# Residual additions of two norms moved from VectorE to GpSimd in a two-layer decoder step

### What is the reference?

```python
mix = concat(o_h, o_a, o_g) @ w_out
h = h + rms_norm(mix, norm_post_mix)                 # mix norm
u = square(relu(rms_norm(h, norm_pre_mlp) @ w_up))
h = h + rms_norm(u @ w_down, norm_post_mlp)          # down norm
h = h + sigmoid(h @ w_ple_gate) * (p_i @ w_ple)
```

### What does the change do?

The addition of the scaled `Y` to `H` is taken out of VectorE's two loops and issued by GpSimd, with the same waits and semaphores: the mix additions ahead of its cache copies of this part, the down additions behind them. VectorE keeps the scalings, accumulations and remainders.

```diff
                 @block.gpsimd
                 def _(pool):
+                    def add_residual(k, n, ready):
+                        pool.wait_ge(y_normed, n + 1)
+                        nc.gpsimd.tensor_tensor(H[:, k], H[:, k], Y[:, k], ALU.add).then_inc(ready, 1)
+
+                    for k in range(KT):
+                        add_residual(k, k, h_mix)
                     for b in range(2, DEC_BATCH):
                         pool.wait_ge(lin_mm, Q[f"up{5 * (b - 2)}"] + 1)
                         copy_cache(pool, b)
+                    for k in range(KT):
+                        add_residual(k, KT + k, h_down)
...
-                    def add_residual(k, n, ready):
-                        dve.wait_ge(y_normed, n + 1)
-                        tt_(H[:, k], H[:, k], Y[:, k], ALU.add).then_inc(ready, 1)
-
-
                     for k in range(KT + 2):
                         if k < KT:
                             normed(k, W_MIX)
-                        if 1 <= k <= KT:
-                            add_residual(k - 1, k - 1, h_mix)
                         if k >= 4:
                             accumulate(k - 3, sq_h, acc_h)
...
                     for k in range(KT + 2):
                         if k < KT:
                             normed(k, W_DOWN)
-                        if 1 <= k <= KT:
-                            add_residual(k - 1, KT + k - 1, h_down)
                         if k >= 2:
                             dve.wait_ge(x_hi, 3 * KT + k - 1)
                             remainder(XL[:, k - 2], H[:, k - 2], XH[:, k - 2], x_split)
```

### What does the profiler show before the change?

How to read it: one execution, slowest core, us unless ns; L and a number is a source line. 1 busy time by engine, 2 the same in 40 slices (tenths; PEclk the granted TensorE clock), 3 DMA queues, 4 the chain that set the end, 5 groups by cost and what they waited for, 6 DMA issues and landing times. The chain is left out here.

```text
span 2095.7 us, 35698 instructions
## 1 busy us (share of the span) xinstructions
PE 1924.8 (92%) x15744; PEld 1721.2 (82%) x15744; DVE 850.7 (41%) x1267; ACT 636.2 (30%) x937; POOL 72.9 (3%) x88
## 2 busy tenths in 40 slices
PE   5999998888799999997979999988797999999977
PEld 4977876558699999997968768765596999999967
DVE  5322445433632433335444133455427323333353
ACT  4321112444432322232344111125534222222232
POOL 0002002000000000000000020020000000000000
PEclk9985897999899999998989859969998999999989
DMA  7321404862282736251152231068514638255312
GB/s 275 111 91 42 133 1 155 294 241 81 74 300 88 275 127 209 101 183 61 54 182 80 84 122 50 2 217 311 182 60 154 238 103 303 86 201 171 120 46 95
DMA packets 71521, 298.74 MB, mean 143 GB/s; under 512 B 5696, under 2 KB 27968, under 8 KB 69696
## 3 DMA queue, kind: packets, MB, share of 16 engines
q1 hardware_dynamic: 63936, 196.11, 26.7%
q0 software_dynamic: 7424, 100.27, 13.7%
HBM read 288.11 MB, written 108.53 MB: 189 GB/s over the span
## 5 line engine op out<-in xcount | busy, mean ns | idle before, releaser
L1410 PE MATMUL pair<-x_hi_part,w_hi_part 128*128 128x288 f32 x1536 | 464.3, 302 | 47.2 <-DVE x_lo_part L1585 47.1
L1411 PE MATMUL pair<-x_lo_part,w_hi_part 128*128 128x288 f32 x1536 | 458.6, 299 | 0.0
L1412 PE MATMUL pair<-x_hi_part,w_lo_part 128*128 128x288 f32 x1536 | 456.8, 297 | 0.0
L1410 PEld LDWEIGHTS pair<-x_hi_part,w_hi_part 128*128 128x128 f32 x1536 | 292.7, 191 | 57.8 <-issue 41.2
L1410 PE MATMUL pair<-u_hi_part,w_hi_part 128*128 128x288 f32 x1024 | 303.1, 296 | 0.0
L1411 PE MATMUL pair<-u_lo_part,w_hi_part 128*128 128x288 f32 x1024 | 302.1, 295 | 0.0
L1412 PE MATMUL pair<-u_hi_part,w_lo_part 128*128 128x288 f32 x1024 | 301.1, 294 | 0.0
L1412 PEld LDWEIGHTS pair<-x_hi_part,w_lo_part 128*128 128x128 f32 x1536 | 294.5, 192 | 0.0
L1411 PEld LDWEIGHTS pair<-x_lo_part,w_hi_part 128*128 128x128 f32 x1536 | 293.9, 191 | 0.0
L1585 DVE TENSOR_TENSOR w_lo_part<-raw,w_hi_part 128x1024 fp32r<-128x1024 f32 x160 | 196.0, 1225 | 166.8 <-ACT w_hi_part L1478 166.8
L1478 ACT ACTIVATE w_hi_part<-raw 128x1024 fp32r<-128x1024 f32 x160 | 168.8, 1055 | 241.6 <-PE pair L1412 241.6
(11 more groups left out here) (209 smaller groups left out, 2613.6 us busy)
## 6 DMA issues: line engine op xcount, KB each, us to landing
raw<-w_units SPq DMA_DIRECT2D x202, 512.0 KB, 3.5
ck_out<-ck POOLq DMA_DIRECT2D x16, 3060.0 KB, 14.4
cv_out<-cv POOLq DMA_DIRECT2D x16, 3060.0 KB, 23.1
arena<-ck SPq DMA_DIRECT2D x8, 1920.0 KB, 8.0
more<-ck SPq DMA_DIRECT2D x8, 1920.0 KB, 11.1
arena<-cv SPq DMA_DIRECT2D x8, 1920.0 KB, 13.3
tail<-cv SPq DMA_DIRECT2D x8, 1920.0 KB, 10.1
raw<-w_first SPq DMA_DIRECT2D x12, 512.0 KB, 4.9
```

The costliest lines, as they stand in the source:

```text
L1410: nc.tensor.matmul(out, wh[:, cols], xh[:, k, t], start=n == 0, stop=False)
L1411: nc.tensor.matmul(out, wh[:, cols], xl[:, k, t], start=False, stop=False)
L1412: mm = nc.tensor.matmul(out, wl[:, cols], xh[:, k, t], start=False, stop=n == KT - 1)
```

### How fast was the old version?

| | before |
|---|---|
| time, median of 3 | 2100.69 us |
| profiled execution | 2097.26 us, span 2095.7 us |
| granted TensorE clock, mean | 0.916 |
| TensorE matmuls busy | 1924.8 us (92%) |
| VectorE busy | 850.7 us (41%) |
| ScalarE busy | 636.2 us (30%) |
| GpSimd busy | 72.9 us (3%) |

### What happened to the run time?

The kernel now needs 0.56% more time.

The change makes the kernel slower: 2107.61 us (median of 6, 2105.10 to 2112.52) against 2096.28 us before (median of 6, 2091.31 to 2100.75). The ratio is 1.0056, with a 95% interval of 1.0035 to 1.0076, that is 7 to 16 us more.

What follows compares the result with a forecast made beforehand. VectorE's chain of three operations per tile was taken to bound both norms. Taking turns with GpSimd's additions was to cost 0.58 us more per tile, 18.6 us over 32 tiles, giving 2119 us, range 2107 to 2131 us.

Steps and rivals of the forecast that it cites:

- VectorE sets the pace of both norms, so their length arrives at the end: Both norms: VectorE runs three operations per tile without a gap, 2.07 us, and TensorE waits for the last.
- Scaling, addition and third operation take turns: Norm tiles: VectorE's scaling, GpSimd's addition and VectorE's accumulation or remainder exclude each other, 2.65 us per tile.
- The estimate of 1.25 us for an addition: GpSimd's residual addition of 576 elements per partition, from a traced one of 2880 elements in 6.26 us.
- 0.58 us more per tile, 18.6 us over 32 tiles: Both norms in two layers, eight tiles each: 2.65 us per tile after the change instead of 2.07.
- handing over between the engines: Norm tiles: lost back-to-back issue and the hop from GpSimd to ScalarE may add a few microseconds.
- the first additions save some behind scalings: Norms: the first additions hide behind scalings and may save some of the added time; no size given.
- The total of 2119 us, from 2107 to 2131: Whole kernel: predicted time and range, with chance 0.87 of being slower by over 0.2%.
- The way to the other side, 2088 us: Norms: most additions run beside scalings, down norm nears 1.40 us per tile; chance of faster by over 0.2%: 0.07.

### Why was the prediction right in its direction and its cause, and too high in its size?

**The main cause.** GpSimd's addition of two tensors in SBUF and VectorE's operations on two tensors in SBUF do not run at the same time. The change therefore does not take the additions off VectorE's path; it puts a 1.27 us addition where a 0.67 us one was. With the 32 additions kept on GpSimd and only the second operand of the scalings, the reciprocal root, moved to PSUM, so that scaling and addition can overlap, the kernel took 2094.33 us instead of 2107.61; the same move with the additions on VectorE gave 2096.39, no difference from the 2097.44 of the kernel before that the runs can tell. With the additions on VectorE and 32 unused ones of the same shape on GpSimd it took 2133.19 us, although nothing on the path waited for them. With fills of the same length instead, which read nothing, it took 2094.29 us.

The Trainium skill says this in "SBUF — State Buffer", section "Who interferes with whom": a VectorE instruction with two SBUF inputs contends with a GpSimd instruction that reads SBUF, and not with one that only writes it. The runs agree on both halves: 1.23 us lost per addition, no difference beside the fills (ratio 0.9992, interval 0.9980 to 1.0005). The same section of the Trainium skill says that a VectorE instruction with at most one SBUF input, outside the two-port modes, does not contend; the scaling with its root in PSUM, which has one tensor left in SBUF and took 0.80 us beside running additions, agrees.

**VectorE sets the pace of both norms, so their length arrives at the end.** Right in the main: the four stretches that hold the norms (in each layer from the first mix scaling to the first result of the up product, and from the first down scaling to the layer's last square) grew by 15.35 us and the median by 11.3; with the additions on GpSimd that nobody used they grew by 39.5 us and the median by 35.8.

**Scaling, addition and third operation take turns, 0.73 + 1.25 + 0.67 = 2.65 us per tile.** Right in kind, 0.10 us too long: the steady period is 2.55 us, made of 0.61 + 1.27 + 0.67. The prediction took 0.73 us for the scaling, but a VectorE operation that has been shut out ends 0.61 us after GpSimd's. That was to be read from the trace of the kernel before, where a VectorE product in layer one's attention ended 0.62 us after the GpSimd addition that had held it up. The estimate of 1.25 us for an addition, scaled from 2880 elements to 576, was good: it ends 1.27 us after the VectorE operation ahead of it.

**0.58 us more per tile, 18.6 us over 32 tiles.** This is the term that missed: 15.35 us in the four stretches, 0.48 us per tile, and the difference is the 0.10 us above. The prediction also let handing over between the engines add a few microseconds, or the first additions save some behind scalings. Neither shows: from the end of one VectorE operation to the end of the addition it is the 1.25 us that was counted and 0.02 us more, and the stretches grew by 3.54 to 3.98 us where eight tiles at 0.48 us make 3.84.

**The total of 2119 us, from 2107 to 2131.** Too high by 11.4 us; the measured 2107.61 us lies only 0.6 us above the lower end of the range. Of the 11.4 us, 3.0 us is the size of that term (18.3 us above the base instead of 15.35). The base was the median of three runs, 2100.69 us; six runs gave 2096.28, so 4.4 us was in the base. The other 4.0 us is that the medians differ by 11.3 us and the four stretches by 15.35, which the interval of the ratio (7 to 16 us) just holds. Outside the norms the profiled execution after was 7.5 us shorter: 2.66 us in the first mixer, ahead of all changed code, 3.80 us in the second and about 1 us in the second MLP. TensorE did the same matmuls faster there: they were busy 477.18 us in the first mixer against 479.52 before, and 475.46 against 479.07 in the second. Between 50 and 56 us, for example, the granted clock was 1.00 after, the upper of its two levels throughout, and 0.72 before, a mean of both.

The kernel with unused additions shows the same, mixers of 534.7 and 524.2 us against 537.1 and 526.6 before and a median that grew 3.7 us less than its stretches. The two kernels with the root in PSUM, one with the additions on GpSimd and one on VectorE, had second mixers of 528.6 and 526.9 us. So in both kernels with longer norms the mixers were shorter, in one profiled execution of each; why the clock was granted otherwise there, and how much of the 4.0 us is chance, stays open.

**The way to the other side, 2088 us, in which the scaling does not exclude GpSimd.** It did not occur, as the scaling reads two tensors from SBUF. Made true by way of PSUM it is worth less than was forecast: a tile of the down norm costs 1.88 us, not about 1.40, because the remainder still takes turns with the addition. That gave 0.9984 of the time before (interval 0.9974 to 0.9994), about 3 us.

### What carries over to other kernels?

Before work moves from VectorE to GpSimd, look at what both read. Where VectorE's operations read two tensors from SBUF and GpSimd's read SBUF too, as here, count the sum of both engines' times, with GpSimd's slower rate (here 1.27 us for an addition that takes 0.67 us of VectorE's time), instead of the longer of the two. Look for one GpSimd operation in the trace that overlaps a VectorE one and compare the latter with its normal length: here a product of VectorE that took 4.97 us beside a long GpSimd addition, and 0.74 us otherwise, stood in the trace of the kernel before. Where one operand can lie in PSUM, part of the overlap comes back: the scalings took 0.80 us beside GpSimd's additions instead of 1.96.

### What was not expected of the hardware?

A shut-out can look like a slow engine on both sides at once: GpSimd's addition had rows of 1.86 us and VectorE's scaling 1.96 us, where the addition ended 1.27 us after VectorE's operation ahead of it and the scaling alone takes 0.81 us. A VectorE operation that was shut out ended 0.61 us after GpSimd's, 0.12 us less than the 0.73 us that a scaling adds on the path otherwise; that its start-up is over by then would explain it, but no run shows this. While GpSimd filled 128x1408 elements with zero in 1273 ns, VectorE's operations kept their lengths.
